# Running sum by block, earlier first query loads, branch tiles behind the last gate stores, and two token chunks per sweep of the last weights

**Profile.** The page is one execution under the profiler, slowest core; times in us unless marked ns, Lnnn a source line. Parts: engine busy times, 40 slices in busy tenths (PEclk is TensorE's granted clock), DMA queues, the critical chain, the costliest instruction groups (busy, mean ns, idle before and its releaser), DMA issues.

```text
span 3235.7 us, 58419 instructions; the slowest of 8 cores (3207.5 to 3235.7 us)
## 1 busy us (share of the span) xinstructions
PE 3081.9 (95%) x19938; PEld 1916.8 (59%) x19938; DVE 1503.2 (46%) x2163; ACT 1281.2 (40%) x2538; POOL 667.3 (21%) x822
## 2 busy tenths in 40 slices
PE   7999878899999998999999999999998899999997
PEld 4566545555555555666666666666665566665443
DVE  2211157778777784545454522222221344443565
ACT  1233376666666675444444444444443000000111
POOL 2001024334444442222222210000000000000233
PEclk8999989999999999999999999999999999999999
DMA  9567747877777855333342344445467766669742
GB/s 151 122 158 160 164 121 142 159 150 147 163 165 147 150 101 123 85 69 86 68 89 65 78 107 139 128 130 131 130 169 218 230 171 174 167 164 219 265 169 92
DMA packets 229850, 458.55 MB, mean 142 GB/s; under 512 B 69660, under 2 KB 123628, under 8 KB 222840
## 3 DMA queue, kind: packets, MB, share of 16 engines
q0 software_dynamic: 59776, 165.88, 30.7%
q1 hardware_dynamic: 169784, 288.93, 28.8%
HBM read 440.00 MB, written 163.08 MB: 186 GB/s over the span
## 4 chain that ended last, share of the span: by engine, by line
PE 84%; DMA 7%; issue 3%; ACT 2%; DVE 2%; SPq 1%; POOL 1%; DVEq 0%; ACTq 0%; POOLq 0%
PE bank L156 63%; PE bank L153 21%; DMA g_scr<-T 2%; DMA xT<-xT 1%; DMA v_scr<-vT_o 1%; DMA vT_o<-T 1%; ACT pt L173 1%; DVE acc L183 1%; DMA ring<-w_o 1%; ACT L173 1%; DMA mv_scr<-mvT_o 1%; DMA q<-q_scr 1%; SPq L1136 1%; DVE bank L191 0%; DMA cum_scr<-cumP 0%
## 5 line engine op out<-in xcount | busy, mean ns | idle before, releaser
L156 PE MATMUL bank<-xT,wsa 128*128 128x352 bf16 x3696 | 661.5, 315 | 18.3 <-DVE wsa L183 17.2
L183 DVE TENSOR_TENSOR T<-bank,es 128x704 f32<-128x704 f32 x237 | 210.5, 888 | 741.1 <-PE bank L156 677.8
L156 PEld LDWEIGHTS bank<-xT,wsa 128*128 128x128 bf16 x3696 | 361.2, 98 | 218.6 <-issue 22.7
L178 ACT ACTIVATE bank<-bank 128x352 f32<-128x352 f32 x711 | 320.6, 451 | 402.7 <-PE bank L156 395.6
L153 PE MATMUL bank<-a,ring 128*128 128x352 bf16 x3072 | 461.8, 314 | 11.3 <-DVE tr L183 11.3
L153 PEld LDWEIGHTS bank<-a,ring 128*128 128x128 bf16 x3072 | 301.7, 98 | 171.4 <-issue 11.7
L156 PE MATMUL bank<-xT,psa 128*128 128x352 bf16 x1968 | 354.8, 316 | 0.0
L156 PE MATMUL bank<-xs,psb 128*128 128x352 bf16 x1824 | 329.0, 315 | 11.1 <-ACT bank L178 11.1
L156 PE MATMUL bank<-xs,wsa 128*128 128x352 bf16 x1848 | 331.7, 314 | 5.7 <-ACT bank L178 5.6
L156 PE MATMUL bank<-xs,psa 128*128 128x352 bf16 x1776 | 319.0, 314 | 9.9 <-ACT bank L178 9.9
L156 PE MATMUL bank<-xT,psb 128*128 128x352 bf16 x1824 | 324.5, 313 | 0.0
(11 more groups left out here) (171 smaller groups left out, 3338.2 us busy)
## 6 DMA issues: line engine op xcount, KB each, us to landing
g_scr<-T SPq DMA_DIRECT2D x72, 704.0 KB, 4.2
g<-g_scr SPq DMA_DIRECT2D x144, 352.0 KB, 4.5
psb<-w_in POOLq DMA_DIRECT2D x52, 512.0 KB, 8.8
psa<-w_in POOLq DMA_DIRECT2D x50, 512.0 KB, 7.1
x<-xp SPq DMA_DIRECT2D x16, 1024.0 KB, 5.8
y_p<-x SPq DMA_DIRECT2D x16, 1024.0 KB, 3.9
kT_o<-T SPq DMA_DIRECT2D x36, 352.0 KB, 6.9
vT_o<-T SPq DMA_DIRECT2D x36, 352.0 KB, 7.2
```

Of the source, the lines that this page charges most:

```text
L156: return lambda e: e.matmul(out, lhsT=lhsT, rhs=rhs, start=start, stop=stop, skip_group_check=True)
L178: return e.activation(out=out, in_=in_, func=AF.Copy)
L183: return lambda e: e.tensor_tensor(out=out, in0=in0, in1=in1, op=op)
```

**Timings so far.**

| | before |
|---|---|
| median of 3 runs (range) | 3241.08 us (3237.96 to 3241.51) |
| the profiled execution | 3237.7 us, span of its slowest core 3235.7 us |
| spans of the 8 cores | 3207.5 to 3235.7 us, mean granted clock 0.981 to 0.986 |
| TensorE busy (PE) | 3081.9 us, 95% |
| VectorE, ScalarE, GpSimd busy | 1503.2, 1281.2, 667.3 us |
| chain that ended last | PE 84%, DMA 7%, issue 3%, ACT 2%, DVE 2% |
| DMA | 458.55 MB, mean 142 GB/s |

**Computes.**

```python
# per core: 2048 prompt tokens + 64 sample tokens, D_MODEL 2048, 12 heads of 128
z = x @ w_in                        # q,k,v,f,g_fox | B,C,h,g_conv | mq,g_mem
logf = log_sigmoid(f + fox_bf)      # (T, 12), float32
cum  = cumsum(logf, axis=tokens)    # the running sum
# A) per head, causal
s = (q @ k.T) * 128**-0.5 + cum[:, None] - cum[None, :]
o_fox = softmax(where(causal, s, -1e30)) @ v
# B) y = B * conv3(C * h)          C) 4 heads x 256 over 256 memory tokens
y_u = (o_u * silu(g_u)) @ w_u_out   # u = fox, conv, mem
gates = sigmoid(x @ w_merge + b_merge)        # three of 2048 channels
m = g1 * y_fox + g2 * y_conv + g3 * y_mem
h = m @ w_o
y = layernorm(2**0.25 * x + h) * ln_g + ln_b
```

**Modification.** The running sum `cumP` gets one resource per block, so that a scan waits for the scan of the block before it and no longer for the store of that block. The query and running-sum tiles of attention are allocated, and their loads registered, when the tiles of keys and values are (ten pairs into phase one's last list) and not at its end; for head 0 the five transposing loads of values are placed 12 us apart. The model's delays of several loads and of the last attention product grow. The weight-sum tiles of a pair are marked free 1.5 us later in the order. Five of the nine branch tiles are loaded 3 us after phase four's end and no longer directly at it or before it. Piece 8 of `w_o` gets a place of its own and is loaded early. In phase six the first two token chunks go together through 14 of the 16 pieces, in all eight banks, and each finishes the last two by itself. At the end SyncE waits for semaphores of output stores alone.

```diff
class DmaSem:
-    __slots__ = ("sem", "count", "name")
+    __slots__ = ("sem", "count", "name", "out")
 
...
         self.count = 0
+        self.out = False
 
...
 
-    def dmasem(self, name):
+    def dmasem(self, name, out=False):
         d = DmaSem(name)
+        d.out = out
         self.dmasems.append(d)
...
                 for d in self.dmasems:
-                    if d.count > 0:
+                    if d.out and d.count > waited.get(d.sem, 0):
                         engobj.wait_ge(d.sem, d.count)
...
         t.free = Flag(True)
-        t.d = [S.dmasem(f"T{i}_{k}") for k in range(2)]
+        t.d = [S.dmasem(f"T{i}_{k}", True) for k in range(2)]
         t.dp = [S.dmasem(f"Tp{i}_{k}") for k in range(2)]
...
         if last:
-            pr.wsf[0].set()
+            E.later(1.5, pr.wsf[0].set)
         ee = Flag()
...
         if last:
-            pr.wsf[1].set()
+            E.later(1.5, pr.wsf[1].set)
         E.later(0.22, lambda: when([ee], lambda: bcopy(bank[:, be, 0:NB], [bankr[be]], bb, f2.set)))
...
         if last:
-            pr.wsf[2].set()
+            E.later(1.5, pr.wsf[2].set)
         def add():
...
     lcT = P0.tile("lcT", [H, PAST], F32, [r_lc])
-    r_cum = Res("cum")
-    cumP = P0.tile("cumP", [H, NP], F32, [r_cum])
+    r_cum = [Res(f"cum{b}") for b in range(6)]
+    cumP = P0.tile("cumP", [H, NP], F32, r_cum)
     r_cus = Res("cus")
...
     E.op(DVE, 2.5, SCAN(cumS[:, 0:PAST], lcT[:, 0:PAST], PAST, 0.0), [r_lc, r_const], [r_cus])
-    d_lf = S.dmasem("lf")
+    d_lf = S.dmasem("lf", True)
     d_cs = [S.dmasem(f"cs{b}") for b in range(7)]
...
         init = 0.0 if tb == 0 else cumP[:, t0 - 1:t0]
-        E.op(DVE, 0.9, SCAN(cumP[:, t0:t0 + np_], logfT[:, t0:t0 + np_], np_, init), [r_lf[tb], r_const, r_cum], [r_cum])
+        E.op(DVE, 0.9, SCAN(cumP[:, t0:t0 + np_], logfT[:, t0:t0 + np_], np_, init), [r_lf[tb], r_const] + r_cum[max(tb - 1, 0):tb], [r_cum[tb]])
         sdma(O["lf_o"][:, t0:t0 + n], logfT[:, t0:t0 + n], [r_lf[tb]], [], d_lf)
-        sdma(cum_scr[:, t0:t0 + np_], cumP[:, t0:t0 + np_], [r_cum], [r_cscr[tb]], d_cs[tb])
+        sdma(cum_scr[:, t0:t0 + np_], cumP[:, t0:t0 + np_], [r_cum[tb]], [r_cscr[tb]], d_cs[tb])
         lfd[tb + 1].set()
...
         for c in range(16):
-            E.pe(TR(bk[:, c * H:(c + 1) * H], cumP[:, c * 128:(c + 1) * 128], identf[0:H, 0:H]), 96, [r_cum, r_const], [rb])
+            E.pe(TR(bk[:, c * H:(c + 1) * H], cumP[:, c * 128:(c + 1) * 128], identf[0:H, 0:H]), 96, r_cum + [r_const], [rb])
         for c in range(9):
...
             r = Res(f"m32{i}")
-            m32.append((SB.at(MEM0 + 8192 + 1024 * i, f"m32{i}", [128, MT], F32, [r]), r, S.dmasem(f"m32{i}")))
+            m32.append((SB.at(MEM0 + 8192 + 1024 * i, f"m32{i}", [128, MT], F32, [r]), r, S.dmasem(f"m32{i}", True)))
     mbk = [0]
...
     A = Obj()
-    A.start = Flag()
+    A.start, A.init = Flag(), Flag()
     PVLAG = 1.5
...
         A.none = Blk(True)
+        A.q = R.ring("q", 3, [128, 512], BF16).items
+        A.cq = R.ring("cq", 3, [128, 512], F32).items
+        A.d_q = [S.dmasem(f"q{i}") for i in range(3)]
+        A.d_cq = [S.dmasem(f"cq{i}") for i in range(3)]
         for h in range(H):
             open_head(h)
+        for b in A.blocks:
+            open_ld(b)
 
...
         R = A.R
-        A.q = R.ring("q", 3, [128, 512], BF16).items
-        A.cq = R.ring("cq", 3, [128, 512], F32).items
         A.pt = R.ring("pt", 6, [128, 512], BF16).items
...
         A.d_kc, A.d_vc = S.dmasem("kc"), S.dmasem("vc")
-        A.d_q = [S.dmasem(f"q{i}") for i in range(3)]
-        A.d_cq = [S.dmasem(f"cq{i}") for i in range(3)]
         A.d_sg = [S.dmasem(f"sg{i}") for i in range(2)]
...
             open_block(b)
+        A.init.set()
 
...
             at = [blk(5 * (h - 1) + (0, 1, 3, 4, 4)[g]).started] if h >= 1 else []
-            when([vsr] + hf + at, lambda g=g: vt(g))
+            when([vsr] + hf + at, lambda g=g: E.later(12.0 * g if h == 0 else 0.0, lambda: vt(g)))
         cf = [A.cfree[h - 1]] if h >= 1 else []
...
 
-    def open_block(b):
+    def open_ld(b):
         h, qb, i, t0, n = b.h, b.qb, b.i, b.t0, b.n
         b.q, b.rq = A.q[i % 3]
-        b.on, b.ron = A.on
-        b.ab, b.rab = A.ab[i % 2]
-        b.sg, b.rsg = A.sg[i % 2]
         if qb == 4:
             b.cq, b.rcq, dcq = cqs[h % 2], r_cqs[h % 2], d_cqs[h % 2]
-            b.acc, b.racc = A.accs
-            b.pacc = blk(i - 5)
         else:
             b.k = 4 * h + QORD.index(qb) - (1 if QORD.index(qb) > 2 else 0)
-            b.acc, b.racc = A.acc[b.k % 2]
             (b.cq, b.rcq), dcq = A.cq[b.k % 3], A.d_cq[b.k % 3]
-        p2, p1_ = blk(i - 2), blk(i - 1)
         prm = [x for x in A.blocks[:i] if x.qb < 4]
-        if qb < 4:
-            b.pacc = prm[-2] if len(prm) >= 2 else A.none
         cqp = prm[-3] if len(prm) >= 3 else A.none
-        prn = [x for x in A.blocks[:i] if x.qb in (1, 2, 3)]
-        onp = prn[-1] if prn else A.none
         def ld():
...
             sdma(b.cq[:, 0:n], cum_scr[h:h + 1, t0:t0 + n].partition_broadcast(128), rs, [b.rcq], dcq, 6.5, b.cqr.set)
-        when([cqp.cqdone, cqp.eqe] if qb < 4 else [blk(i - 10).cqdone, blk(i - 5).started], lambda: E.later(1.5, ldc))
+        when([cqp.cqdone, cqp.eqe] if qb < 4 else [blk(i - 10).cqdone, blk(i - 5).started], lambda: E.later(4.0, ldc))
+
+    def open_block(b):
+        h, qb, i, t0, n = b.h, b.qb, b.i, b.t0, b.n
+        b.on, b.ron = A.on
+        b.ab, b.rab = A.ab[i % 2]
+        b.sg, b.rsg = A.sg[i % 2]
+        if qb == 4:
+            b.acc, b.racc = A.accs
+            b.pacc = blk(i - 5)
+        else:
+            b.acc, b.racc = A.acc[b.k % 2]
+        p2, p1_ = blk(i - 2), blk(i - 1)
+        prm = [x for x in A.blocks[:i] if x.qb < 4]
+        if qb < 4:
+            b.pacc = prm[-2] if len(prm) >= 2 else A.none
+        prn = [x for x in A.blocks[:i] if x.qb in (1, 2, 3)]
+        onp = prn[-1] if prn else A.none
         def ldg():
             sdma(b.sg[:, 0:n], sg_scr[h][:, t0:t0 + n], [r_sgs[h][p] for p in tt(t0, n)], [b.rsg], A.d_sg[i % 2], 4.5, b.sgr.set)
-        when([p2.fin] + [sgf[h][p] for p in range(3)], lambda: E.later(2.5, ldg))
+        when([p2.fin] + [sgf[h][p] for p in range(3)], lambda: E.later(4.0, ldg))
         eq, req = A.eq
...
             E.op(POOL, 1.4 * n / 512 + .1, TT(b.sg[:, 0:n], b.sg[:, 0:n], b.acc[:, 0:n], ALU.mult), [b.rsg, b.racc], [b.rsg], b.accfree.set)
-            when([b.ond, b.allpv, p2.stored], lambda: E.later(2.4 if qb in (0, 4) else 0.0, fin3))
+            when([b.ond, b.allpv, p2.stored], lambda: E.later(4.0 if qb in (0, 4) else 0.0, fin3))
         b.fin2 = lambda: when([b.sgr], fin2)
...
                 if first:
-                    if not (b.qready.done and b.cqr.done and b.nbe.done and A.kready[b.h].done and b.pacc.accfree.done
+                    if not (A.init.done and b.qready.done and b.cqr.done and b.nbe.done and A.kready[b.h].done and b.pacc.accfree.done
                             and (b.qb != 4 or A.cready[b.h].done)):
...
         E.loop(one(order3[2 * c + 1]))
-    sdma(O["cvp_o"], utail[:], [r_ut], [], S.dmasem("utail"))
-    sdma(O["cvs_o"], ustail[:], [r_ut], [], S.dmasem("ustail"))
+    sdma(O["cvp_o"], utail[:], [r_ut], [], S.dmasem("utail", True))
+    sdma(O["cvs_o"], ustail[:], [r_ut], [], S.dmasem("ustail", True))
 
...
             stream.append((("WO", u, j), I[OUTW[u]][j], NCH[u]))
-    for k in range(8, 16):
+    for k in range(9, 16):
         stream.append((("WOB", k), I["w_o"][k], 0))
...
                 load_a(0, p)
+            if p == 0:
                 load_a(1, p)
...
     PAIR = Ring([0, 2, 4, 6])
-    load_a(2, 1)
-    load_a(0, 2)
-    load_a(1, 2)
-    load_a(2, 2)
+    def rest_a():
+        for u, p in ((1, 1), (2, 1), (0, 2), (1, 2), (2, 2)):
+            load_a(u, p)
+    E.later(3.0, rest_a)
 
     wob = {}
-    WOBOFF = [XS0 + 4096 * i for i in range(4)] + [XS0 + 16896 + 4096 * i for i in range(4)]
+    WOBOFF = [XS0 + 4096 * i for i in range(4)] + [XS0 + 16896 + 4096 * i for i in range(4)] + [WS0]
     def load_wob(k):
...
         S.add(POOL, DMA(wob[k][0][:], I["w_o"][k]), writes=[r], dmasem=S.dmasem(f"wob{k}"))
+
+    E.later(40.0, lambda: load_wob(8))
 
...
     d_x32 = {id(r): S.dmasem(f"x32_{i}") for i, (t, r) in enumerate(x32)}
-    d_yo = {id(r): S.dmasem(f"yo_{i}") for i, (t, r) in enumerate(x32)}
+    d_yo = {id(r): S.dmasem(f"yo_{i}", True) for i, (t, r) in enumerate(x32)}
 
...
     lnb = SB.at(AT + 38912, "lnb", [128, D], F32, [r_ln[1]])
-    L0 = Region(SB, WS0, WS0 + 6144)
+    L0 = Region(SB, WS0 + 4096, WS0 + 6144)
     r_stat = [Res(f"stat{i}") for i in range(3)]
...
     def wo_piece(k):
-        if k < 8:
+        if k in wob:
             return wob[k][0], wob[k][1]
...
 
+    KO = [8] + list(range(8)) + list(range(9, 16))
+    hb0 = {}
     for tc, (t0, tn) in enumerate(TCH):
...
         o0 = t0 - 256 * (tc // 2)
-        hb = [HB.next() for _ in range(4)]
```

(27 more changed lines are left out.)

**After the run.** The edit hardly moved the run time (-0.36%).

The kernel after took 3227.0 us in the median of its undisturbed runs (3223.8 to 3232.5), against 3240.9 us before; the ratio is 0.9964 with a 95% interval of 0.9951 to 0.9977, some 12 us faster (the two medians lie 14 us apart). The forecast was 3191 us, so about a quarter of the forecast gain came.

The account below looks back on a forecast made before the run. TensorE, busy 95% of the span, was taken as the bound, so only its idle stretches could give time back. The terms 14 + 19 + 16 + 6 = 55 us, less 5, gave 50 us and 3191 us, range 3173 to 3213.

Parts of the forecast that it names:

- waits that reappear: Over the whole kernel: 5 us taken off the 55 us sum for waits that come back, leaving 50 us.
- The start: Running-sum scan: one resource per block lets the second scan follow at once; 12 us plus 2 us for the clock.
- Attention's start: Queries enter the sync queue before the spread transposes: 16 of 21 us of TensorE waits, plus 3 for the clock.
- Gates to branches: Before the branches: five tile loads behind the gate stores free the temporary tile earlier; 14 us plus 2 of clock.
- The last weights: Arrival of output weights: sweeping two chunks halves the rate at which weights are wanted; 6 us of TensorE's 7.4 us short.
- The rest: Final waits for outputs only, later weight-sum and store positions: left out of the sum.
- The way to slower: Attention: moved gate loads and finishing products stall it by more than all gains, about 3255 us; chance of slower 0.02.

**Why the prediction was wrong.**

**Outcome.** The kernel became 12 us faster (ratio 0.9964, 0.9951 to 0.9977), and the forecast was 50 us. The main cause is that two parts of the change account for the gain, the shorter list of final waits (5.5 us) and the part on attention's start with its earlier query loads (some 8 us), while in the three other places the idle time of TensorE was real but was exchanged for a wait of about the same length for the next transfer that was late. With those three new waits relieved by changes of a few lines, and everything else as it was, the ratio was 0.9911 (0.9889 to 0.9933), and the median core ended 17 us earlier. The step of the forecast that failed is thus the one from waits taken away to time won: it added up 55 us of them in four places and took off 5 us for waits that reappear, while those places gave 8 us at attention's start, nothing at the start and a loss of 3.5 in the last two.

**The start: 14 us forecast, 0 measured.** The step said that a resource per block lets the second scan follow at once and frees VectorE, so TensorE's 17.2 us of idle go. That held: the first matmul on the sums of the second pair's weights came at 49.4 us instead of 61.1. What failed was to take time won at one point as won at the end of the stage. The transposes of the running sum, which end it, began at 145.3 us against 145.0 before. TensorE now reached the work behind the first query unit 12 us earlier, and its results go into the result tile that the first query unit's store still read. On core 0 this store, a casting store on GpSimd's software queue behind the input loads, was issued from 70.3 us on and took up to 21.6 us before, and was issued from 58.4 us on and took up to 33.7 us after: it landed at 92 us in both, 0.9 us after the last input load issued ahead of it. These are the two answers of the trace for the store on core 0, of before and of after (durations of issues, first and last start, who waited for it, and time to landing, min/median/max); before, nobody waited for it, and after, ScalarE waited 10.0 us for the tile:

```profile
L165 POOL DMA_DIRECT2D q_scr<-T x4: 533/538/546, 70.3 to 103.5; - x4
...
DMA to landing us min/median/max: 2.5/12.1/21.6
```

```profile
L167 POOL DMA_DIRECT2D q_scr<-T x4: 531/534/541, 58.4 to 104.7; - x4
...
  ACT T L180: 10.0, 2
...
DMA to landing us min/median/max: 2.5/18.2/33.7
```

With a third tile for that unit the transposes began at 133.9 us, without any new wait; so the tile was the cause, and not the bytes of input. The Trainium skill, in DMA: Bandwidth & Descriptors, section Two DMAs through the same engine are not ordered, states that within one queue of one DMA engine descriptors start in order, though their writes need not complete so; that the store landed right behind the last input load, whenever it was issued, agrees with it.

**Attention's start: 19 us forecast, about 8 measured.** The step said that the waits for transposes (9.3 us) and for the first query (12.1 us) would mostly go. The second went, and the stage to memory attention took 847.9 us instead of 859.6 to 869.1 (two executions with the old order); TensorE's idle time in it fell from 67.7 to 58.2 us (medians of the cores). The first did not go. It was put down to the transposing loads that hold the sync queue, and taking four of the five out of the way of the gate store was not enough: the one that stayed ahead of it takes 17.8 us to land, and the store lands within 1 us behind it on every core. That load also starts later, because the copy of the values in DRAM that it reads took 29.4 us instead of 21.9. So the store was issued 8 us earlier and landed 5.5 us later, at 347.9 us (medians of the cores), and the stretch of the memory tokens, in which this lies, grew by 3.9 us. In the chain of waits of core 2, whose times are near those of the slowest core, the 30 us copy of values is followed by one transposing load (L1141) and a gate store of 16 us:

```profile
303.58 30.44 DMA v_scr<-vT_o
334.19 1.61 SPq L1141
335.80 0.06 issue
335.86 16.32 DMA sg_scr<-T
```

Before, on this core, that store was issued behind 20 us of transposing loads and landed in 2.90 us. With this part undone and all else kept, the copy took 22.3 us again, and the kernel was at 0.9991 (0.9978 to 1.0005) of the time before. Why the copy takes longer was not tested; query and running-sum loads are now issued just ahead of it.

**Gates to branches: 16 us forecast, a loss of 2 measured.** The step said that with five tile loads behind the last gate store the temporary tile comes free early. It did come free earlier, as the last gate store landed in 12.6 us instead of 27.0. But the gate loads were forgotten, which are issued behind the same five loads: three of them, issued from 2505.8 us on, took 29.5 to 30.2 us, against a median of 3.9 us for such loads before, and landed 1.8 to 3.5 us behind the last tile. TensorE waited 13.6 us for a product on VectorE, against 11.3 before. This is the trace's answer on the gate tiles in that window:

```profile
L167 SPq DMA_DIRECT2D g<-g_scr x3: 319/542/603, 2505.8 to 2506.8; - x3
...
  DVE tr L185: 23.2, 1
...
DMA to landing us min/median/max: 29.5/30.0/30.2
```

With three of the five tiles (5.6 MB) issued later, that wait was 3.8 us, but 5.7 us of waits for the tiles themselves appeared, and the stage won 5.7 us. The forecast had also said that each token part has some 19 us of matmuls before the next part's tiles are wanted; that was right about the tiles, for which TensorE waited 1.7 us in the kernel after, and said nothing about gates. The Trainium skill, in DMA: Bandwidth & Descriptors, section Issuing engines are not separate DMA queues, states that all transfers run on the same 16 engines and interleave; the gate load that grew from about 4 to 30 us beside 9.2 MB of tiles agrees. No run separates this from mere order in the sync queue, on which tiles and gates both stand.

**The last weights: 6 us forecast, a loss of 1.3 measured.** The step said that two chunks per sweep halve the rate at which weights are wanted. The waits for weights did go. But the sweep needs all eight banks at its first piece, and the upper ones still held branch products that VectorE could not take, since their gates came late: VectorE waited 14.7 us for gates there before too, and one chunk's four banks hid most of that. TensorE waited 8.9 us for those products instead of 5.4 us for weights and 1.9 for a product; the forecast had put all of its 7.4 us down to weights. With one chunk swept and piece 8 still loaded early, the stage took 243.9 us, against 248.0 with two and 246.7 before. So the mechanism of the chunks was wrong in sign here, and the gain most likely lies in a part that the forecast didn't count, the early piece; it was not run alone.

**The rest: left out of the sum, 5.5 us measured.** The forecast named the final waits and did not count them. At the end SyncE went through 144 instructions behind its last store issue, 7.6 us; now there are 9, and 2.1 us. With this part alone on the kernel before the ratio was 0.9977 (0.9963 to 0.9990). A look at the gap between the last row of VectorE (3226.10 us plus 0.74) and the end of the span (3235.7 us) in the trace of before would have shown 9 us in which no compute engine worked.

**The way to slower did not come up.** The forecast's strongest way to a slower kernel was that new places of gate loads and last products stall attention. Its stage became shorter.

**What to carry to other kernels.**

Ahead of each wait that a change takes away, look up the next event on the same engine that does not move with it (a landing behind a long queue, a buffer with two uses in flight) and count only the time up to that; the three places where this was missed held 36 of the 55 us forecast. A transfer put behind others moves those ahead of it forward and delays all that is issued after it, so the loads that run all the time (here the gates) must be counted too. The tail behind the last compute instruction can be serial time: read it from the span and the last rows.

**What the runs showed that I had not expected.**

Waits that are long satisfied are not free on SyncE: in the kernel before they follow each other at about 51 ns (3213.34, 3213.40, 3213.45 us), so that 135 fewer of them are some 6.9 us less (an estimate, 135 times 51 ns). The tail became 5.5 us shorter and not 6.9, because the short list has a gap of 1.6 us in which it waits for the last store to land, and in the long list that landing passed unseen behind the other waits. The Trainium skill, in Advanced Engine Details and Errata, section Network/Comms, gives 50 to 100 ns for reading a semaphore value from a sequencer on trn2; the spacing agrees with the lower figure, if a satisfied wait is one such reading, which no run here shows.

Loads of 352 KB took 30 us behind 9.2 MB of tile loads, seven times their usual 4 us, though they were issued 10 to 12 us after them: here a small transfer on a loaded queue landed just behind the large ones, 1.8 us after the last.
